# Attention with the turned probabilities of two query blocks side by side and one product with the values for both

## The edit

The turned probabilities of two consecutive query blocks of a head are put side by side in one tile, `[P, tiles, 256]`. `values(w)` multiplies both with each value tile in one product of 256 columns. Where one block of the pair has a key tile that the other lacks (layer 1), that tile comes last in the order of turning and has a product of 128 columns. The values of a pair run after the turn in an odd round `j`, for steps `j - 3` and `j - 2`. The result of both blocks is stored by one ScalarE instruction of 256 columns. The scores of step `j` now wait until the low part of step `j - 4` has been read from their slot. In layer 1 the second turned tile lies in the third weight buffer, so that the third block of the output weights is loaded when the attention has ended. In layer 0 some temporary tiles change places.

```diff
@@ -233,16 +233,18 @@
     v0 = b0.pair("v0", [P, 6, P])
     p0 = [b0(f"p0_{i}", [P, T]) for i in range(2)]
     pt0_start = b0.at
-    pt0 = [b0.pair(f"pt0_{i}", [P, T]) for i in range(2)]
+    pt0 = [b0.pair(f"pt0_{i}", [P, 6, 2 * P]) for i in range(2)]
+    pt0_end = b0.at
     b0.at = pt0_start
     qx0 = [b0(f"qx0_{h}", [P, T]) for h in range(2)]
     rk0 = b0("rk0", [P, T])
     kx0_0 = b0("kx0_0", [P, T])
-    b0.at = pt0_start + 4 * T * 4
...
-    pt1 = [b1.pair(f"pt1_{i}", [P, 5 * P]) for i in range(2)]
+    pt1 = [b1.pair("pt1_0", [P, 5, 2 * P])]
+    raw2 = Area(raw_start + 2 * 3 * U * 4)
+    pt1 += [raw2.pair("pt1_1", [P, 5, 2 * P])]
...
         slots_split(AT["out1"].u)
-        load_list("out1", [W[TR_OUT1 + n] for n in range(3)], 3)
+        for n in range(3):
+            if n == 2:
+                sp.wait_ge(s_phase, 4 * (PHASES["att1"] + 1))
+            load(W[TR_OUT1 + n], n, raw_full)
...
@@ -742,6 +749,17 @@
     def operands(l):
         return (q0, k0, v0, p0, pt0, mix0) if l == 0 else (q1, k1, v1, p1, pt1, mix1)
 
+    def turn_order(l, j):
+        tiles = steps_of(l)[j][2]
+        common = [kt for kt in tiles if kt in steps_of(l)[j ^ 1][2]]
+        return common + [kt for kt in tiles if kt not in common]
+
+    def turned_tiles(l, j):
+        n = len(steps_of(l)[j][2])
+        x = slice(j % 2 * P, (j % 2 + 1) * P)
+        return ([t[:, 0:n, x] for t in operands(l)[4][j // 2 % 2]],
+                slot(j % 4, 0, n * P).rearrange("p (t c) -> p t c", c=P))
+
     def att_pe(pe, l, i, before, nxt, head):
 
         A = a_sem[l]
@@ -751,7 +769,9 @@
 
         def scores(j):
             h, b, tiles, nl, _ = steps[j]
-            pe.wait_ge(A["oev"], i * J + (j + 1))
+            pe.wait_ge(A["lo"], i * J + (j + 1))
+            if j % 2:
+                pe.wait_ge(A["oev"], i * (J // 2) + (j + 1) // 2)
             s = j % 4
             qs = [t[:, h, b * P:(b + 1) * P] for t in q]
             if l == 0:
@@ -767,47 +787,53 @@
         def turn(j):
             tiles = steps[j][2]
             pe.wait_ge(A["p"], i * J + (j + 1))
-            for n in range(len(tiles)):
-                ins = pe.transpose(slot(j % 4, n * P, (n + 1) * P), p[j % 2][:, n * P:(n + 1) * P], ident[:, :])
+            for n, kt in enumerate(turn_order(l, j)):
+                c = tiles.index(kt)
+                ins = pe.transpose(slot(j % 4, n * P, (n + 1) * P), p[j % 2][:, c * P:(c + 1) * P], ident[:, :])
             ins.then_inc(A["t"], 1)
 
-        def values(j):
-            tiles = steps[j][2]
-            pe.wait_ge(A["lo"], i * J + (j + 1))
-            for n, kt in enumerate(tiles):
-                ins = mm3(pe, slot(j % 4, 768, 896), [t[:, kt, :] for t in v],
-                          [t[:, n * P:(n + 1) * P] for t in pt[j % len(pt)]], n == 0, n == len(tiles) - 1)
+        def values(w):
+
+            j = 2 * w + 1
+            pe.wait_ge(A["lo"], i * J + (4 + j + 1))
+            orders = [turn_order(l, j - 1), turn_order(l, j)]
+            short, full = sorted(orders, key=len)
+            half = orders.index(full)
+            done = [(kt, n, 0, 2 * P) for n, kt in enumerate(short)]
+            done[1:1] = [(kt, n, half * P, (half + 1) * P) for n, kt in enumerate(full) if n >= len(short)]
+            for n, (kt, at, a, b) in enumerate(done):
+                ins = mm3(pe, slot(j % 4, 768 + a, 768 + b), [t[:, kt, :] for t in v],
+                          [t[:, at, a:b] for t in pt[w % 2]], n == 0, n == len(done) - 1, True)
             ins.then_inc(A["o"], 1)
 
-        for j in range(J + 3):
+        for j in range(J + 2):
             if j < J:
                 before(j)
                 scores(j)
             if j == J + 1 and nxt:
                 head(nxt[0])
-            if j >= 3:
-                values(j - 3)
             if 1 <= j <= J:
                 turn(j - 1)
+            if j >= 3 and j % 2:
+                values((j - 3) // 2)
...
+        def out(w):
+            h, b = steps[2 * w][:2]
+            act.wait_ge(A["o"], i * (J // 2) + (w + 3))
+            act.activation(mix[h * 64:(h + 1) * 64, ds(i, 1), b * P:(b + 2) * P],
+                           slot((2 * w + 1) % 4, 768, 1024)[h * 64:(h + 1) * 64, :], ACT.Copy).then_inc(A["oev"], 1)
 
         for j in range(J + 3):
             if j == J + 2 and nxt:
                 head(nxt[0])
-            if j >= 3:
-                out(j - 3)
+            if j >= 4 and j % 2 == 0:
+                out((j - 4) // 2)
...
-                n = len(steps[j - 1][2]) * P
                 act.wait_ge(A["t"], i * J + (j + 2))
-                act.wait_ge(A["o"], i * J + j)
-                act.activation(pt[(j - 1) % npt][0][:, 0:n], slot((j - 1) % 4, 0, n), ACT.Copy
-                               ).then_inc(A["hi"], 1)
+                act.wait_ge(A["o"], i * (J // 2) + ((j - 1) // 2 + 1))
+                dst, src = turned_tiles(l, j - 1)
+                act.activation(dst[0], src, ACT.Copy).then_inc(A["hi"], 1)
...
-            n = len(steps[j][2]) * P
             dve.wait_ge(A["hi"], i * J + (j + 1))
-            dve.tensor_tensor(pt[j % npt][1][:, 0:n], slot(j % 4, 0, n), pt[j % npt][0][:, 0:n].bitcast(F32),
-                              ALU.subtract).then_inc(A["lo"], 1)
+            dst, src = turned_tiles(l, j)
+            dve.tensor_tensor(dst[1], src, dst[0].bitcast(F32), ALU.subtract).then_inc(A["lo"], 1)
...
             pe.sem_inc(a_sem[l]["t"], 2)
             pe.sem_inc(a_sem[l]["o"], NPT[l])
+            pe.sem_inc(a_sem[l]["lo"], 4)
...
-            pe.wait_ge(A["oev"], i * 12 + 2)
+            pe.wait_ge(A["oev"], i * 6 + 1)
```

More of the change, by code:

```diff
@@ L240, in _build @@
     kx0_0 = b0("kx0_0", [P, T])
-    b0.at = pt0_start + 4 * T * 4
     sqq0 = b0("sqq0", [P, 2, T])
+    kx0 = [kx0_0, b0("kx0_1", [P, T])]
+    assert b0.at <= pt0_end
+    b0.at = pt0_end
     sqk0 = b0("sqk0", [P, T])
     sqr = b0("sqr", [P, T])
-    kx0 = [kx0_0, b0("kx0_1", [P, T])]
     b1 = Area(att_start)
@@ L841, in att_dve @@
         J = len(steps)
-        npt = NPT[l]
         def turned(j):
-            n = len(steps[j][2]) * P
             dve.wait_ge(A["hi"], i * J + (j + 1))
-            dve.tensor_tensor(pt[j % npt][1][:, 0:n], slot(j % 4, 0, n), pt[j % npt][0][:, 0:n].bitcast(F32),
-                              ALU.subtract).then_inc(A["lo"], 1)
+            dst, src = turned_tiles(l, j)
+            dve.tensor_tensor(dst[1], src, dst[0].bitcast(F32), ALU.subtract).then_inc(A["lo"], 1)
         for j in range(J + 2):
@@ L1085, in pair0 @@
             A, u = a_sem[0], AT["pr0"].u
-            pe.wait_ge(A["oev"], i * 12 + 4)
+            pe.wait_ge(A["oev"], i * 6 + 2)
             pe.wait_ge(A["ksq"], i + 1)
@@ L1192, in head1 @@
             A, u = a_sem[1], AT["pr1"].u
-            pe.wait_ge(A["oev"], i * 8 + 2)
+            pe.wait_ge(A["oev"], i * 4 + 1)
             pe.wait_ge(lo_ready[1], i + (u[1] + LO0 + 1))
@@ L1198, in pair1 @@
             A, u = a_sem[1], AT["pr1"].u
-            pe.wait_ge(A["oev"], i * 8 + 4)
+            pe.wait_ge(A["oev"], i * 4 + 2)
             pe.wait_ge(lo_ready[0], i + (u[0] + LO0 + 1))
@@ L1354, in _ @@
     def _(act):
-        act.sem_inc(a_sem[0]["oev"], 4)
-        act.sem_inc(a_sem[1]["oev"], 4)
+        act.sem_inc(a_sem[0]["oev"], 2)
+        act.sem_inc(a_sem[1]["oev"], 2)
         for name, tile in CONSTS:
@@ L1716, in queries @@
                 dve.tensor_tensor(qx0[h][:, :], slot(1 + h, 0, T), csg[:, :], ALU.mult).then_inc(A["qx"], 1)
-            dve.wait_ge(A["o"], i * 12 + NPT[0])
+            dve.wait_ge(A["o"], i * 6 + NPT[0])
             queries(0)
@@ L1835, in pair1 @@
             A, u = a_sem[1], AT["pr1"].u
-            dve.wait_ge(A["o"], i * 8 + NPT[1])
+            dve.wait_ge(A["o"], i * 4 + NPT[1])
             dve.wait_ge(A["kstd"], i + 1)
```

## The program it belongs to

```python
def block_attention(q, k, v, scale):
    ...
    def one(qi):
        s = jnp.einsum('bqhd,bkhd->bhqk', qi, k).astype(jnp.float32) * scale
        p = jax.nn.softmax(s, axis=-1).astype(v.dtype)
        return jnp.einsum('bhqk,bkhd->bqhd', p, v)
...
        s_loc = jnp.einsum('bqhd,baqchd->bhqac', qr, ks).astype(jnp.float32) * scale + bias[None].astype(jnp.float32)
        s_ctx = jnp.einsum('bqhd,blhd->bhql', qr, kc).astype(jnp.float32) * scale
        s = jnp.concatenate([s_loc.reshape(B, C_HEADS, GRID_W, wr * wc), s_ctx], axis=-1)
        p = jax.nn.softmax(s, axis=-1).astype(vs.dtype)
        p_loc = p[..., :wr * wc].reshape(B, C_HEADS, GRID_W, wr, wc)
        p_ctx = p[..., wr * wc:]
        return jnp.einsum('bhqac,baqchd->bqhd', p_loc, vs) + jnp.einsum('bhql,blhd->bqhd', p_ctx, vc)
```

## The kernel as it stood

| what | us |
|---|---|
| median of 3 runs | 2612.26 |
| the profiled execution, its own time | 2614.22 |
| its span | 2612.3 |
| TensorE busy in the span | 2353.2 (90%) |
| VectorE busy in the span | 1433.0 (55%) |
| ScalarE busy in the span | 1224.0 (47%) |
| layer 0 attention, 240 to 620: TensorE / VectorE / ScalarE / GpSimd busy | 312.40 / 220.24 / 191.35 / 119.63 |
| mean granted clock there | 0.90 |
| layer 1 attention, part from 1340 to 1850: TensorE / VectorE / ScalarE / GpSimd busy | 446.80 / 269.08 / 214.85 / 125.31 |
| mean granted clock there | 0.89 |
| layer 0, a step of 768 keys, mean of one: maximum / exponential / its sum read / scaling on GpSimd | 0.954 / 0.988 / 0.191 / 1.466 |
| layer 0, same step: high part / low part of the turned probabilities | 0.804 / 0.949 |

### One profiled run, no edit

One profiled execution on the slowest core, in us unless ns is written; L12 is line 12 of the kernel. 1 busy time (PEld: TensorE's weight loads), 2 busy tenths in 40 slices (PEclk: granted clock), 3 DMA queues, 4 the chain that ended last, 5 costly groups with the idle time before them and its releaser, 6 DMA issues. The chain is left out here.

```text
span 2612.3 us, 33468 instructions
## 1 busy us (share of the span) xinstructions
PE 2353.2 (90%) x12520; PEld 1979.7 (76%) x12521; DVE 1433.0 (55%) x1974; ACT 1224.0 (47%) x1797; POOL 286.0 (11%) x226
## 2 busy tenths in 40 slices
PE   4997888889999999999998888888869999998997
PEld 1445777777699999899958877788757777877786
DVE  0324555554344443333345455555448888988997
ACT  1314555554244432332244444443247777777776
POOL 0001333331000000000002222222000000000000
PEclk9998888899999999999998888888978999999999
DMA  6241000003132432443231100002039998998996
GB/s 253 103 193 73 9 9 8 0 25 121 73 121 98 151 136 103 167 157 136 107 147 39 39 38 38 38 39 87 1 116 373 360 359 313 356 352 324 369 356 248
DMA packets 43036, 394.01 MB, mean 151 GB/s; under 512 B 6369, under 2 KB 7265, under 8 KB 13537
## 3 DMA queue, kind: packets, MB, share of 16 engines
q1 hardware_dynamic: 37408, 377.72, 37.8%
q0 software_dynamic: 3600, 13.11, 2.0%
q10 hardware_dynamic: 1872, 1.20, 0.1%
HBM read 381.52 MB, written 11.53 MB: 150 GB/s over the span
## 5 line engine op out<-in xcount | busy, mean ns | idle before, releaser
L592 DVE TENSOR_TENSOR w_lo<-raw,w_hi 128x1024 fp32r<-128x1024 f32 (+1 forms) x181 | 211.0, 1171 | 363.6 <-ACT w_hi L587 363.6
L1967 DVE TENSOR_TENSOR w_lo<-raw,w_hi 128x1024 fp32r<-128x1024 f32 x302 | 362.1, 1223 | 57.8 <-ACT w_hi L1585 48.3
L587 ACT ACTIVATE w_hi<-raw 128x1024 fp32r<-128x1024 f32 (+2 forms) x202 | 200.5, 998 | 340.1 <-PE ps L402 324.5
L1585 ACT ACTIVATE w_hi<-raw 128x1024 fp32r<-128x1024 f32 x302 | 318.4, 1059 | 76.6 <-PE ps L402 62.1
L893 POOL TENSOR_TENSOR p<-p,rinv 128x768 f32<-128x768 f32 (+2 forms) x136 | 158.5, 1165 | 1251.5 <-DVE rinv L881 1251.5
L402 PE MATMUL ps<-xm_hi,w_hi 128*128 128x384 f32 x704 | 238.7, 339 | 0.3 <-issue 0.3
L402 PE MATMUL ps<-xm_hi,w_lo 128*128 128x384 f32 x704 | 235.4, 334 | 0.0
L402 PE MATMUL ps<-xm_lo,w_hi 128*128 128x384 f32 x704 | 235.4, 334 | 0.0
L402 PE MATMUL ps<-w_hi,xq_hi 128*128 128x512 f32 (+1 forms) x576 | 229.9, 399 | 1.9 <-DVE xq_lo L1959 1.5
L402 PE MATMUL ps<-w_lo,xq_hi 128*128 128x512 f32 (+1 forms) x576 | 221.4, 384 | 0.0
L402 PE MATMUL ps<-w_hi,xq_lo 128*128 128x512 f32 (+1 forms) x576 | 221.2, 384 | 0.0
(11 more groups left out here) (316 smaller groups left out, 5461.0 us busy)
## 6 DMA issues: line engine op xcount, KB each, us to landing
raw<-stream SPq DMA_DIRECT2D x168, 1536.0 KB, 8.4
raw_e<-stream SPq DMA_DIRECT2D x33, 1536.0 KB, 9.1
mod_e<-stream SPq DMA_DIRECT2D x15, 1536.0 KB, 9.9
mod_x<-stream SPq DMA_DIRECT2D x10, 1536.0 KB, 11.5
biasb<-bias SPq DMA_DIRECT2D x8, 896.0 KB, 4.5
res<-xT SPq DMA_DIRECT2D x1, 3072.0 KB, 10.1
raw<-fourier SPq DMA_DIRECT2D x2, 1536.0 KB, 11.6
raw<-stream SPq DMA_DIRECT2D x6, 512.0 KB, 3.7
```

The costliest lines, as they stand in the source:

```text
L587: act.activation(whi[r][:, 0:cols], src, ACT.Copy).then_inc(hi_ready[r], 1)
L592: dve.tensor_tensor(wlo[r][:, 0:cols], src, whi[r][:, 0:cols].bitcast(F32), ALU.subtract).then_inc(lo_ready[r], 1)
L1585: act.activation(ring_hi[r][:, :], raw_e[s][:, u % 3, :], ACT.Copy).then_inc(ring_hi_ready[r], 1)
L1967: dve.tensor_tensor(ring_lo[r][:, :], raw_e[s][:, u % 3, :], ring_hi[r][:, :].bitcast(F32), ALU.subtract).then_inc(ring_lo_ready[r], 1)
```

## A guess before measuring

The prediction took one block's chain, no longer hidden at odd blocks, to bound the attention loop. Some 50 us lost in layer 1 and some 5 us in layer 0, added to the kernel before, gave 2665 us, range 2615 to 2715 us.

## Measured

Run time went up by 3.1%.

The kernel after took 2691.66 us, the median of 4 runs (2690.34 to 2699.03), beside 2612.76 us before (2611.98 to 2616.26, 4 runs). The ratio is 1.0306, with a 95% interval of 1.0293 to 1.0320: slower by 78.9 us. The execution that was profiled took 2691.2 us, its span is 2689.4 us.

The account below looks back on a forecast made before the run.

Parts of the forecast that it names:

- A joint product of 256 columns costs what one of 128 costs: Attention value products: a joint product costs one single product; products fall from 1,872 to 984, some 100 us of issue time.
- TensorE's issue time doesn't set the step; the chain of one block does: Layer 1 attention: turns 3.2 us apart, TensorE needs about 2.8 us; from first score addition to scaling takes 4.5 us.
- The 4.3 us said to hide the chain before: TensorE work between a block's scores and its turn before the change, about 4.3 us; 1.3 us at odd blocks after.
- TensorE idles some 3 us in the odd rounds: Attention, odd blocks: only one turn and one score group precede the turn, so TensorE idles some 3 us.
- A pair of blocks of layer 1 takes about 8.3 us against 6.4 us, some 50 us in all: Layer 1 attention: 4.2 to 4.7, plus 0.5, up to 0.7 and 2.5 us per pair; 32 pairs, a few filling the pipeline.
- the clock, which the prediction named as a risk: TensorE behind the new gaps: a lower granted clock would make the loss worse than the sum; no size given.
- Layer 0 loses some 5 us: Layer 0 attention: 20.4 us for a head against 19.9 us, some 5 us over 12 heads.
- up to 0.7 us for the wait for the second block's low part: TensorE after the odd turn waits for the second block's low part on VectorE, up to 0.7 us a pair.
- The late load of the last output weights costs little: Output weights loaded after the attention: said to cost little, no size given.

## Afterwards

### Why the prediction was right

The main cause of the loss is the place of the joint values. They run behind the turn in every second round, so the turn waits with little ahead of it to hide the chain from scores to scaled probabilities, and the next scores wait for turn and values. They also need the low parts of both blocks at once. Moving the same joint values, with the store of their result, one round later and ahead of the turn brought the kernel from 2691.66 to 2621.06 us, 70.6 of the 78.9 us that the change had cost.

- **A joint product of 256 columns costs what one of 128 costs.** Right: they start 0.12 us apart at full clock, the single ones 0.11 us. With the products taken apart again at the same place, the kernel took 2899.95 us, 208 us more.
- **TensorE's issue time doesn't set the step; the chain of one block does.** Right: with 888 products fewer the attention of layer 1 became 55.3 us longer. The turn's wait for the scaled probabilities went from 40.9 to 90.2 us over seven pairs of heads, and VectorE's wait for scores from 15.9 to 67.5 us. (The 4.3 us said to hide the chain before are two value groups, a score group and also a turn, which the words leave out.)
- **TensorE idles some 3 us in the odd rounds.** Right in kind, a little less in size: 1.3, 2.6 and 3.4 us ahead of the three turns of a pair of heads in layer 1 that have joint values behind them, 1.4 to 2.9 us in layer 0.
- **A pair of blocks of layer 1 takes about 8.3 us against 6.4 us, some 50 us in all.** The total is near the 55.3 us measured, but by luck, since two terms are off and make up for each other. From one turn with joint values behind it to the next, two blocks take 10.55 us, and from turn to turn of the same blocks it was 7.01 us before, a loss of 3.5 us where 1.9 were forecast. And only 16 such distances exist, two in each pair of heads, where 50 us at 1.9 us each count some 26. The missing part of the 10.55 us is the clock: with products that nobody reads in the gap (granted clock 0.92 in place of 0.83) the same distance is 8.36 us, which is the 8.3 of the forecast. So the wait is right in kind and in size at that clock. By itself it cost at least 1.74 of the 6.61 us that a pair of heads lost, about a quarter, as 0.92 is more than the 0.89 of before. The other 4.87 us, some 39 us over eight pairs, came back with the clock, which the prediction named as a risk and left out of its sum.
- **Layer 0 loses some 5 us.** This step failed: it lost 23.9 us. The sum allowed up to 0.7 us for the wait for the second block's low part, and took layer 0 by the same account as layer 1. In layer 0 that wait is 2.0 us in one place of five of the six pairs of heads, since VectorE there splits a weight tile for the next projections ahead of the low part and waits 1.01 us for ScalarE to do so. Behind it 8 to 15 of the 18 joint products start 0.21 us apart, at half clock. From turn to turn this place takes 7.2 to 7.3 us, against 3.7 us before; in the last pair of heads, which has no weights to split there, the wait is 0.31 us, all joint products run at full clock, and it takes 4.1 us. That is some 18 of the 23.9 us. The split of the weights as the cause is read from the trace, and no kernel without it was tried. How the 18 us divide between wait and clock stays open, as the products put into the gap ahead of the turns left both the wait and the granted clock here nearly as they were (0.85 to 0.86). That the place of the values causes the loss is shown: at the later place a pair of heads of layer 0 takes 63.28 us in place of 68.92 us.
- **The late load of the last output weights costs little.** Right: the output projection took 45.0 us, against 45.3 us.

The 2665 us forecast were 27 us short: some 19 us of that are layer 0 and some 5 us layer 1, and the forecast lies 2 us under the sum of its own terms.

### What to carry to other kernels

In a software pipeline over several engines, an instruction group on the busiest engine has two jobs: its own work, and the time it gives to the chain of the others. Before it is made shorter or moved, count what is left between the start of a block's chain and the point where that engine needs its end; here, by the count of the prediction, 4.3 us of it fell to 1.3 us in every second round, against a chain of 4 to 4.5 us. Merging two blocks into one product also merges their waits: it starts when the later input is ready, and other work of the engine that makes this input (here the split of a weight tile) now delays it. So a merged product belongs where both inputs have long been ready, and in front of a wait rather than behind it. At the later place tried here the inputs were not always ready either (20.7 us of waits for the low part over seven pairs of heads of layer 1, against 2.9 us before), and that kernel was still 7 us slower than the one before.

Count also how often a forecast step really occurs. Here a pair of heads of layer 1 has four pairs of blocks, and the longer distance stands in it only twice.

### What the runs showed of the hardware

Idle time on TensorE cost twice in layer 1: the wait, and slower products behind it. Products that nobody reads, put into the gap, made the kernel 36 us faster, and the granted clock of layer 1 rose from 0.83 to 0.92. In layer 0 it rose only from 0.85 to 0.86.

More work did not by itself bring the clock back. With the joint products taken apart again at the same place TensorE was busy for 354.03 of 450.10 us in layer 0 (79%), against 70% in the kernel of the change (241.04 of 344.60 us), and its granted clock was lower, 0.70 against 0.85. If all of the 888 products that came back had run at half clock, at 0.21 us each, they would be worth 186 us (an estimate), which is most of the 208 us. Why the clock stayed down there was not tried.
